# A two-block layer kernel on one core: delayed placements in the instruction orders, and delta tiles evacuated by streams

**Profile.** One profiled execution on the slowest core, in us unless ns is written; L12 is line 12 of the kernel. 1 busy time (PEld: TensorE's weight loads), 2 busy tenths in 40 slices (PEclk: granted clock), 3 DMA queues, 4 the chain that ended last, 5 costly groups with the idle time before them and its releaser, 6 DMA issues.

```text
span 2317.1 us, 29035 instructions
## 1 busy us (share of the span) xinstructions
PE 2192.8 (95%) x11559; PEld 1793.0 (77%) x11559; DVE 1092.1 (47%) x2025; ACT 947.4 (41%) x1713; POOL 389.3 (17%) x594
## 2 busy tenths in 40 slices
PE   7886899999788799999999999999999999999998
PEld 5775767767688688887887788787888888888886
DVE  5665444433147434566545665555614342433441
ACT  4644354444345233555455554553313232232220
POOL 5011617403302210000000000003301211010111
PEclk9888999999889899999999999999999999999999
DMA  4355553412562422112111211112121111344232
GB/s 143 109 168 178 163 133 84 101 56 52 178 238 90 142 91 79 37 37 73 35 48 33 68 60 46 37 46 69 48 80 46 46 55 48 126 134 162 92 104 86
DMA packets 169672, 209.76 MB, mean 91 GB/s; under 512 B 36320, under 2 KB 122816, under 8 KB 168000
## 3 DMA queue, kind: packets, MB, share of 16 engines
q1 hardware_dynamic: 148848, 140.71, 19.6%
q0 software_dynamic: 20688, 67.19, 9.2%
HBM read 150.41 MB, written 53.77 MB: 88 GB/s over the span
## 4 chain that ended last, share of the span: by engine, by line
PE 86%; DVE 4%; ACT 3%; DMA 3%; issue 2%; POOL 1%; SPq 1%; DVEq 0%; POOLq 0%; ACTq 0%
PE PS L1735 13%; PE PS L1737 12%; PE PS L1736 12%; PE PS L1729 9%; PE PS L1731 9%; PE PS L1730 9%; PE PS L1695 5%; PE PS L2020 3%; PE PS L1999 3%; PE PS L1829 2%; PE PS L1806 2%; DMA RAW<-in_w_in 1%; DVE WH L2449 1%; PE PS L2052 1%; PE PS L2065 1%
## 5 line engine op out<-in xcount | busy, mean ns | idle before, releaser
L1735 PE MATMUL PS<-WH,HH 128*128 128x512 f32 x1344 | 549.1, 409 | 3.9 <-DVE WK L2504 3.9
L1737 PE MATMUL PS<-WH,HL 128*128 128x512 f32 x1344 | 528.4, 393 | 0.0
L1736 PE MATMUL PS<-WH,HH 128*128 128x512 f32 x1344 | 527.5, 392 | 0.0
L1729 PE MATMUL PS<-HH,WH 128*128 128x512 f32 (+1 forms) x976 | 403.2, 413 | 24.2 <-DVE WH L2449 24.2
L1731 PE MATMUL PS<-HH,WH 128*128 128x512 f32 (+1 forms) x976 | 385.4, 395 | 0.0
L1730 PE MATMUL PS<-HL,WH 128*128 128x512 f32 (+1 forms) x976 | 385.1, 395 | 0.0
L1735 PEld LDWEIGHTS PS<-WH,HH 128*128 128x128 f32 x1344 | 255.1, 190 | 61.5 <-issue 10.5
L1737 PEld LDWEIGHTS PS<-WH,HL 128*128 128x128 f32 x1344 | 254.1, 189 | 55.5
L1736 PEld LDWEIGHTS PS<-WH,HH 128*128 128x128 f32 x1344 | 255.4, 190 | 45.5
L2449 DVE SCALAR_TENSOR_TENSOR WH<-RAW,WK,WH 128x512 fp32r<-128x512 f32 (+2 forms) x248 | 185.2, 769 | 209.0 <-ACT WH L2074 208.4
L1729 PEld LDWEIGHTS PS<-HH,WH 128*128 128x128 f32 (+1 forms) x976 | 184.8, 189 | 64.5 <-DVE WH L2449 26.8
(11 more groups left out here) (317 smaller groups left out, 2907.5 us busy)
## 6 DMA issues: line engine op xcount, KB each, us to landing
RAW<-in_w_in SPq DMA_DIRECT2D x200, 256.0 KB, 3.0
RAW<-in_w_out SPq DMA_DIRECT2D x32, 256.0 KB, 3.4
sig_d<-WK POOLq DMA_DIRECT2D x32, 256.0 KB, 2.4
WK<-sig_d POOLq DMA_DIRECT2D x32, 256.0 KB, 3.2
WK<-in_rpb POOLq DMA_DIRECT2D x16, 480.0 KB, 3.8
RAW<-in_w_in SPq DMA_DIRECT2D x32, 192.0 KB, 3.3
dnc_d<-TM SPq DMA_DIRECT2D x12, 512.0 KB, 4.8
TM<-dnc_d SPq DMA_DIRECT2D x10, 512.0 KB, 4.2
```

Source lines behind the costliest of these rows:

```text
L1729: e.matmul(ps, wh, hh, start=k == 0, stop=False)
L1735: e.matmul(ps, hh, wt[:, 0:width], start=k == 0, stop=False)
L1736: e.matmul(ps, hh, wt[:, 512:512 + width], start=False, stop=False)
L1737: mm = e.matmul(ps, hl, wt[:, 0:width], start=False, stop=k == 7)
```

**Timings so far.**

| | before |
|---|---|
| time, median of 3 runs | 2324.99 us (2315.35 to 2326.78) |
| the profiled execution | 2318.85 us |
| its span | 2317.1 us |
| PE busy | 2192.8 us, 95% |
| DVE busy | 1092.1 us, 47% |
| ACT busy | 947.4 us, 41% |
| POOL busy | 389.3 us, 17% |
| chain of waits, share of PE | 86% |

**Task.**

```python
h = _rmsnorm(x, norm_w)
proj = jnp.einsum('bld,de->ble', h, w_in)
aq, ak, av, az, dq, dk, dv, dz, b_f, a_f, b_b, a_b = _split_proj(proj)
...
qkv = jax.nn.silu(_centred_depthwise_conv(jnp.concatenate([dq, dk, dv], axis=-1), conv_w))
dq, dk, dv = jnp.split(qkv, 3, axis=-1)
dq, dk, dv = _l2norm(to_bhld(dq)), _l2norm(to_bhld(dk)), to_bhld(dv)
...
# per chunk of the delta rule
a_mat = jnp.where(strict, jnp.einsum('bhncd,bhnsd->bhncs', kb, k) * decay, 0.0) + jnp.eye(C)
sol = lax.linalg.triangular_solve(a_mat, rhs, left_side=True, lower=True, unit_diagonal=True)
intra = jnp.einsum('bhncd,bhnsd->bhncs', q, k) * decay
```

**Modification.**

`cn` and `cq` are put 6,000 ns later on the planner's clock than the silu they follow; the stores `cw` and `pl`, the products `dq`, and the store `pa` are put 2,500 ns later, `da` of the first pair and both gathers `d7` 4,000 ns later, and the planner's estimate of a gather grows from 10,000 to 16,000 ns. The evacuations of the `dn` tiles and of `na0` are no longer put straight behind their matmuls with a drain before them: each is a stream (`leave`, `leave_first`) that waits on the planner's clock for its buffer while further tiles go on. The drains before `na0` fall away; the matmuls of a tile whose bank is still held by such a tile drain that tile first, as before only `dn0` did. After `na0` all its eight tiles are drained before the ring of banks is cut down to two.

```diff
--- before.py
+++ after.py
@@ -378,7 +378,7 @@
         "dx": [act(1024)],
         "d6": [("pe", 900), dve(1024)],
         "dq": [("pe", 900), dve(1024)],
-        "d7": [("dma", 10000)],
+        "d7": [("dma", 16000)],
         "d8": [act(1024), ("pool", 200)],
         "da": [act(1024), ("dma", 12000)],
         "e0": [("pe", 500), ("act", 800)],
@@ -421,7 +421,7 @@
 
     def waiting(held):
 
-        return held and held[:2] == ("tile", 0) and ("g", *held[1:], 7) in plan.known and ("ev", *held[1:]) not in plan.known
+        return held and held[0] == "tile" and held[1] < 5 and ("g", *held[1:], 7) in plan.known and ("ev", *held[1:]) not in plan.known
 
     def take(item):
         ring = state["ring"]
@@ -472,7 +472,7 @@
 
         before = place[item][1]
         if before:
-            if before[:2] == ("tile", 0):
+            if before[0] == "tile" and before[1] < 5:
                 plan.drain(has("ev", *before[1:]))
             if before[0] == "tile":
                 before = ("ev" if evacuator(before[1]) == "act" else "ed", *before[1:])
@@ -508,6 +508,25 @@
                 put("ev", b, (c, th))
                 yield
             plan.spawn(conv(0, c))
+
+    def leave(b, t):
+
+        c, th = t
+        h = int(BLOCKS[b][2])
+        yield has("xb", 1)
+        yield has("g", b, t, 7)
+        if c < 3 and 3 * h + c >= NCONV:
+            before = divmod(3 * h + c - NCONV, 3)
+            yield has("cn", *before) if before[1] < 2 else has("cv", *before, 4)
+        put("ev", b, t)
+        if c < 3 and th:
+            plan.spawn(conv(h, c))
+
+    def leave_first(b, t):
+        yield has("cn", 3, 1)
+        yield has("cv", 3, 2, 4)
+        yield has("g", b, t, 7)
+        put("ev", b, t)
 
     def gemm(b, ready=None, after=None):
         tiles = tiles_of(b)
@@ -532,12 +551,10 @@
                 plan.pump()
             name = BLOCKS[b]
             if evacuator(b) == "act":
-                if b < 9 and isinstance(t, tuple) and t[0] < 3 and 3 * int(name[2]) + t[0] >= NCONV:
-                    before = divmod(3 * int(name[2]) + t[0] - NCONV, 3)
-                    plan.drain(has("cn", *before) if before[1] < 2 else has("cv", *before, 4))
-                if b == 0:
-                    plan.drain(has("xb", 1))
-                put("ev", b, t)
+                if b < 5:
+                    plan.spawn(leave(b, t) if name[:2] == "dn" else leave_first(b, t))
+                else:
+                    put("ev", b, t)
             else:
                 if BLOCKS[b][0] == "m":
                     slot(("ed", b, t), "sg", 2)
@@ -545,8 +562,6 @@
                     slot(("ed", b, t), "fin", 4)
                 put("ed", b, t)
             state["open"] = None
-            if b < 9 and isinstance(t, tuple) and t[0] < 3 and t[1]:
-                plan.spawn(conv(int(name[2]), t[0]))
             if after:
                 after(t)
             if not end and prepped[0] < 8 * b + n_slot:
@@ -633,9 +648,12 @@
             yield
         put("cs", h, c)
         yield
+        plan.now[0] += 2500.0
+        yield
         plan.aside("cw", h, c)
         if c < 2:
             put("cq", h, c)
+            plan.now[0] += 6000.0
             yield
             take(("cn", h, c))
             put("cn", h, c)
@@ -705,8 +727,12 @@
             yield
             if n and ("da", 0) not in plan.known:
                 yield has("d9", 0, 14)
+                plan.now[0] += 4000.0
+                yield
                 put("da", 0)
                 yield
+            plan.now[0] += 4000.0
+            yield
             put("d7", n)
             yield
             put("d8", n)
@@ -743,19 +769,20 @@
         if name == "dz":
             plan.drain(has("da", 1))
             plan.spawn(gate_side())
-        if name == "na0":
-            plan.drain(has("cn", 3, 1))
-            plan.drain(has("cv", 3, 2, 4))
         if name == "na1":
             plan.drain(has("co", 3, 2))
         gemm(b)
-        if b < 5:
+        if b < 4:
             put("dg", b)
+        if b == 3:
+            put("dg", 4)
         if name == "dn0":
             plan.spawn(gates())
         elif name[:2] == "na":
             n = int(name[2])
             if n == 0:
+                for t in range(8):
+                    plan.drain(has("ev", b, t))
                 use_ring([0, 1], "na")
                 for _ in range(NTAB):
                     table()
```

**Forecast.** TensorE, busy 95% of the span, was taken to set the time, its idle time in the first layer's projection being winnable. Gains at the wait, its clock and 60 to 90 us, less later losses, gave about 18 us: 2307 us, range 2290 to 2321.

**Outcome.** The kernel now needs 1.4% less time.

| | before | after |
|---|---|---|
| median | 2323.29 us (2315.35 to 2326.78, 4 runs) | 2289.70 us (2285.26 to 2292.05, 4 runs) |
| ratio after / before | | 0.9856, 95% interval 0.9836 to 0.9876 |
| span of the profiled execution | 2317.1 us | 2283.5 us |
| PE busy | 2192.8 us | 2183.6 us |
| PE idle (span less busy) | 124.3 us | 99.9 us |

What follows compares the result with a forecast made beforehand.

Steps and rivals of the forecast that it cites:

- TensorE sets the time and the wait of 16.37 us is the largest piece: TensorE busy 95% of the span; largest idle piece between `dn3` and `na0`, 16.37 us waiting for the last key's square.
- 12 to 16 us of the wait are won: Between `dn3` and `na0`: drains gone and sum 6 us later put `na0` tiles ahead, winning 12 to 16 us.
- 2 to 4 us by the clock after the wait: Sixteen matmuls after the wait and following tiles: the low clock goes too, winning 2 to 4 us.
- 2 to 4 us between 60 and 90 us: Stretch losing 6.4 us at clock 0.77: streams in place of drains should win 2 to 4 us.
- 0 to 5 us lost again between 270 and 300 us: Stretch losing 11.3 us waiting for weights: `na1` comes sooner upon them, 0 to 5 us lost again.
- The sum is about 18 us: Total over the wait, the clock after it and the two stretches: about 18 us won.
- The strongest way to the other side: Later convolutions, `na1` waiting for stores of heads 2 and 3, later inversions: 20 us new waits eat the gain, 2330 us.

**Why it became 33.6 us faster, and where the forecast fell short.**

The main cause of the 33.6 us: TensorE no longer stops between the last delta block (`dn3`) and the first attention block (`na0`). Before, it waited there 16.37 us for the square of the last key, because the sum of that square stood in its order ahead of every matmul of `na0`. In the new order 26 of the 64 k-steps of `na0` stand in front of that sum, the square ends 9.7 us before TensorE comes to it, and the wait is zero. With the clock that had fallen around it, the stretch of `dn3` accounts for 20.5 of the 33.4 us that the two traces differ by up to the output projection (idle 18.7 to 0.0 us, clock 1.8 to 0.0 us).

Two runs bear on it. With only `na0` freed and nothing else changed, the sum stands 12 k-steps into `na0` and still stops TensorE for 5.93 us; the kernel took 2309.4 us against 2320.5. With the whole change and only the two drains before `na0` put back, the wait is 9.91 us and the kernel took 2295.3 us, 25.2 us under its own before, where the whole change won 33.6. So letting `na0` start is worth some 8 us on top of the rest of the change, which by itself had already shortened the wait from 16.37 to 9.91 us.

The change has two parts: streams (the tiles of `dn` and `na0` leave PSUM when their buffer is free, while further tiles go on, and the drains are gone) and delays (sums, stores, products and gathers are put later). With the streams alone, no delay, the kernel took 2298.2 us against 2320.5; with the delays alone, drains kept, 2297.1 us; with both, 2289.7 us (before 2323.3). The gains of 22.3 and 23.4 us do not add, and they do not come from the same place. The table has what TensorE lost up to the output projection, in us: idle time, and half of its busy time at 1.2 GHz. What is left of each trace up to there is 631 to 635 us in all of them.

| kernel | `dn2` | `dn3` and `na0` | the other stretches | sum |
|---|---|---|---|---|
| before | 13.2 | 22.4 | 110.0 | 145.6 |
| the whole change | 6.7 | 2.2 | 103.5 | 112.4 |
| streams alone | 0.0 | 19.4 | 104.3 | 123.7 |
| delays alone | 5.0 | 12.0 | 109.5 | 126.5 |
| whole change, drains before `na0` back | 6.9 | 14.3 | 102.4 | 123.5 |
| only `na0` freed | 12.8 | 14.1 | 101.6 | 128.5 |
| only gathers and store of the inverses later | 12.6 | 15.4 | 119.8 | 147.8 |
| only other stores and second product later | 7.1 | 10.3 | 118.2 | 135.6 |

Between `dn3` and `na1` the two parts need each other: the streams alone won 3.0 us there, the delays alone 10.4, both 20.2. The streams alone did take away the wait on the square, but other waits of 4.75 and 3.96 us in `na0` and the low clock came in its place. Their gain came from `dn2`, where they won 13.2 us and the whole change only 6.5. Each row is one trace, so a few us in the other stretches can be chance.

A wait has two ends, when the result is there and when it is asked for. The streams move the second: the sum comes 26 k-steps into `na0` with the delays, 14 without them. The delays move the first too: with the gathers later, three more weight loads go out ahead of them and the wait falls to 8.11 us. That ScalarE's order is also freer for the square is argued, no run isolates it.

Step by step, as the forecast had it:

- *TensorE sets the time and the wait of 16.37 us is the largest piece.* Right. All that was won is idle time of TensorE (24.4 us) and its low clock.
- *12 to 16 us of the wait are won, since the sum comes 6 us later and weights will hold up the second half of the matmuls put in front.* Right in kind (on the planner's clock the sum comes 8.5 us later, 2.5 of them ahead of the square): one wait of 2.24 us on such weights stands in `na0` after. Idle time in `dn3` and `na0` together fell from 18.7 to 2.2 us, 16.5 us, just over the upper end.
- *2 to 4 us by the clock after the wait.* Right: the clock cost 1.8 and 2.0 us in these two blocks before and nothing after.
- *2 to 4 us between 60 and 90 us.* Too much: the idle time of `dn1` grew from 6.4 to 6.8 us, the clock there gave 2.1 us back, 1.7 us in all.
- *0 to 5 us lost again between 270 and 300 us.* In `na1` idle time fell by 3.6 us and the clock took 3.6 us: nothing won or lost. `na2` and `na3` lost 2.0 us.
- *The sum is about 18 us.* This is the step that failed: the sum put two stretches at nothing, without a reason. The terms that it counted measured 22 us (16.5, 3.8, 1.7 and 0); `na2` and `na3` lost 2.0 us, the start won 0.8, and the two stretches left out won 6.5 and 6.1. The first, `dn2`, could be read off beforehand: TensorE was busy 25.8 of the 30 us from 120 to 150 us at a mean clock of 0.72, lower than the 0.77 of the stretch from 60 to 90 us, which was counted. Two waits for weights in `dn2`, 4.08 and 2.27 us, went with 17 us at half clock, and the new order has one wait of 4.80 us with 7 us at half clock: 6.5 us won, 4.9 of them by the clock. The second, gate and delta rule, lost 56.9 us to idle time and clock against 63.0. No run isolates it: the same stretch measured 240.7 to 248.9 us in the eight traces, so part of it may be chance.
- *The strongest way to the other side: new waits eat the gain, 2330 us.* It did not come about in the change. A part of it was seen elsewhere: with only the gathers and the store of the inverses later, `na0` began 8.5 us sooner, but 3.5 us were left by `dz`, and the kernel took 2318.3 us against 2325.5.

Of the delays, putting the gathers and the store of the inverses later halves the wait (16.37 to 8.11 us) and gives 7.2 us; putting the other stores and the second product later brings it to 6.77 us and gives 17.6 us; all delays together give 23.4 us with a wait of 7.64 us. The second of these runs holds a part of the first: the first eight gathers wait for the stores, and were issued at 228.9 us behind 53 weight loads, against 205.8 us behind 47 before and 208.9 us behind 50 where they were moved on purpose. So the runs do not say what the stores do without the gathers. Why the second gives so much more with nearly the same wait is not settled: in its one trace its lead over before is 10.5 us where `dz` begins (523.2 against 533.7 us), while that of the gathers shrinks from 8.5 us at `na0` to 3.5 us there. What the 6,000 ns between the square and its sum do by themselves is open.

The Trainium skill, page "PSUM — Partial Sum Buffer", section "Engine vs sequencer instructions", says that matmuls start and complete in program order, and that the queues of the other compute engines are strictly first in, first out. The trace of before agrees: sixteen one-column matmuls, of 1.9 us in sum at full clock, held back all of `na0` for 16.37 us.

**What to carry to other kernels.**

- Where the engine that sets the time executes in order, a small instruction on a side chain should stand so late that its input is surely there; here a sum moved behind some tiles of independent work cost nothing, and it had cost 16.37 us. The price is that finished tiles stay in PSUM a while longer.
- Sum up idle time and lost clock block by block over the whole stretch in which the order changes, also where the idle time alone looks small: the block left out here held 6.5 us.
- Gains of two parts of a change are compared block by block before they are added or called the same: 22.3 and 23.4 us alone gave 33.6 together, and the first came mostly from `dn2` (13.2 us), while the two together won most at the start of `na0` (20.2 us, where they alone won 3.0 and 10.4).

**What the runs showed of the hardware.**

- Short waits near each other were dear in `dn2`: 6.4 us of waits went with 17 us at 1.2 GHz before, and 4.8 us of waits with 7 us after. The Trainium skill, page "TensorE: Matmul & The Clock Gate", section "HAM oscillation — how this bites in real kernels", tells of a matmul kernel that stops for data and starts again at half clock, over and over. By that rule the order with fewer stops keeps the higher clock, and these two traces agree (mean granted clock 0.84 in `dn2` before and 0.93 after, 0.970 and 0.977 over the span).
- Eight gathers of the triangular matrices took the DMA-issuing queue 5.30 us (0.63 us each), and the weight load behind them was issued only at 211.18 us, while ScalarE waited for it 5.89 us. So this weight load was late because other transfers were being issued ahead of it on its queue; with the gathers behind three more loads the wait of TensorE fell from 16.37 to 8.11 us.
